# Rounding the output projection's first weights at steps 5, 8, 11, 14 and 19 of attention

### What is the reference?

```python
h = _rmsnorm(x, norm1_w[l])
u = jnp.einsum('bld,de->ble', h, w_in[l])
...
o_hg = _hgrn2_group(u_q, u_ff, u_fb, u_i, u_g, lb_all[0, l], lb_all[1, l], hg_norm_w[l])
o_att = _attention_group(a_q, a_k, a_v, q_norm_w[l], k_norm_w[l], att_norm_w[l])
mix = jnp.concatenate([o_hg, o_att], axis=-1)
x = x + jnp.einsum('ble,ed->bld', mix, w_out[l])
h2 = _rmsnorm(x, norm2_w[l])
gate, up = jnp.split(jnp.einsum('bld,df->blf', h2, w_gate_up[l]), 2, axis=-1)
x = x + jnp.einsum('blf,fd->bld', jax.nn.silu(gate) * up, w_down[l])
```

### What does the change do?

The rounding of pieces 0 and 1 moves from the ends of steps 2 and 3 to the ends of steps 5 and 8, that of piece 2 from ahead of step 6 to the end of step 11, that of piece 3 from ahead of step 12 to ahead of step 14, and that of piece 4 from ahead of step 16 to ahead of step 19. Piece 5 stays ahead of step 26, and pieces 6 and 7 behind the loop. GpSimd's code is not touched; its remainders follow the roundings.

```diff
@@ -1754,13 +1754,11 @@
                     t = s // 2 - 4
                     act.wait_ge(x_filled, filled(f"hg{t}"))
                     nc.scalar.activation(hg_T[0][:, :, t * P:(t + 1) * P], heads(ps_x[:, :]), ACT.Copy).then_inc(hg_hi, 1)
-                if s == 6:
-                    round_w_out(2)
-                if s == 12:
+                if s == 14:
                     act.wait_ge(q_prep["used"], OT)
                     act.wait_ge(hg_gated, OT)
                     round_w_out(3)
-                if s == 16:
+                if s == 19:
                     act.wait_ge(q_steps, QUERY_STEPS * OT)
                     round_w_out(4)
                 if s == 23:
@@ -1775,8 +1773,8 @@
                 if s in (0, 1):
                     act.wait_ge(hg_copied, s + 1)
                     nc.scalar.activation(squares[s][:, :], hg_sb[:, s, :], ACT.Square).then_inc(hg_squared, 1)
-                if s in (2, 3):
-                    round_w_out(s - 2)
+                if s in (5, 8, 11):
+                    round_w_out((s - 5) // 3)
             act.wait_ge(scored, TOTAL)
             round_w_out(BY_POOL)
             take_products(GROUPS - 1)
```

### What does the profiler show before the change?

The page is one execution under the profiler, slowest core; times in us unless marked ns, Lnnn a source line. Parts: engine busy times, 40 slices in busy tenths (PEclk is TensorE's granted clock), DMA queues, the critical chain, the costliest instruction groups (busy, mean ns, idle before and its releaser), DMA issues.

```text
span 668.1 us, 10930 instructions; the slowest of 8 cores (664.4 to 668.1 us)
## 1 busy us (share of the span) xinstructions
PE 642.2 (96%) x4376; PEld 581.5 (87%) x4376; DVE 385.2 (58%) x620; ACT 392.2 (59%) x556; POOL 252.1 (38%) x146
## 2 busy tenths in 40 slices
PE   7999999999999999999998999999999999999993
PEld 7997989998989898999766888788999999999992
DVE  4558666456665667668689887633543333333334
ACT  5586854575756567498457888936544433444423
POOL 1006304090909082000376020105355555555533
PEclk9999999999999999999999999999999999999997
DMA  7961422454545426149243011072376666666601
GB/s 202 312 233 43 152 94 80 116 173 124 166 124 165 141 88 186 38 131 314 62 127 95 1 53 42 1 250 66 131 201 187 192 180 186 192 183 186 192 3 63
DMA packets 29521, 91.44 MB, mean 137 GB/s; under 512 B 6240, under 2 KB 8416, under 8 KB 28128
## 3 DMA queue, kind: packets, MB, share of 16 engines
q1 hardware_dynamic: 29472, 90.76, 45.2%
HBM read 85.47 MB, written 5.28 MB: 136 GB/s over the span
## 4 chain that ended last, share of the span: by engine, by line
PE 50%; DVE 9%; ACT 4%; DMA 3%; issue 3%; POOL 1%; POOLq 1%; SPq 0%; DVEq 0%; ACTq 0%
PE ps_gu L83 6%; PE ps_gu L81 6%; PE ps_gu L82 6%; PE ps_pv L1600 4%; DMA w_raw<-in_w_halves 3%; PE ps_y L2233 3%; PE ps_y L2234 3%; PE ps_y L2235 3%; PE ps_max L1577 2%; PE ps_pv L1604 2%; PE ps_keys L1589 2%; PE ps_keys L1590 2%; DVE w_half_lo L808 1%; PE ps_value L82 1%; PE ps_value L83 1%
## 5 line engine op out<-in xcount | busy, mean ns | idle before, releaser
L2020 POOL TENSOR_TENSOR gu_lo<-w_chunk,gu_hi 128x1024 fp32r<-128x1024 f32 x44 | 106.4, 2439 | 90.7 <-ACT gu_hi L2038 90.7
L81 PE MATMUL ps_gu<-hT_hi,gu_hi 128*128 128x256 f32 (+1 forms) x368 | 103.9, 282 | 0.3 <-POOL gu_lo L2020 0.3
L83 PE MATMUL ps_gu<-hT_hi,gu_lo 128*128 128x256 f32 (+1 forms) x368 | 103.7, 282 | 0.0
L82 PE MATMUL ps_gu<-hT_lo,gu_hi 128*128 128x256 f32 (+1 forms) x368 | 103.0, 280 | 0.0
L81 PE MATMUL ps_gate<-hT_hi,w_half_hi 128*128 128x256 f32 x288 | 81.4, 282 | 0.0
L82 PE MATMUL ps_gate<-hT_lo,w_half_hi 128*128 128x256 f32 x288 | 81.0, 281 | 0.0
L83 PE MATMUL ps_gate<-hT_hi,w_half_lo 128*128 128x256 f32 x288 | 81.0, 281 | 0.0
L512 POOL TENSOR_TENSOR w_half_lo<-w_raw,w_half_hi 128x1024 fp32r<-128x1024 f32 x18 | 44.7, 2506 | 80.5 <-ACT w_half_hi L588 80.5
L82 PEld LDWEIGHTS ps_gu<-hT_lo,gu_hi 128*128 128x128 f32 x368 | 70.0, 190 | 0.9
L81 PEld LDWEIGHTS ps_gu<-hT_hi,gu_hi 128*128 128x128 f32 x368 | 69.2, 188 | 1.4 <-issue 0.7
L83 PEld LDWEIGHTS ps_gu<-hT_hi,gu_lo 128*128 128x128 f32 x368 | 69.0, 187 | 0.0
(11 more groups left out here) (300 smaller groups left out, 1715.0 us busy)
## 6 DMA issues: line engine op xcount, KB each, us to landing
w_chunk<-in_w_gate_up SPq DMA_DIRECT2D x44, 512.0 KB, 5.2
w_raw<-in_w_halves SPq DMA_DIRECT2D x32, 512.0 KB, 8.1
w_chunk<-in_w_down SPq DMA_DIRECT2D x22, 512.0 KB, 4.1
x_row<-in_x_slots SPq DMA_DIRECT2D x16, 512.0 KB, 4.8
xT<-in_xT_slots SPq DMA_DIRECT2D x6, 1024.0 KB, 10.1
w_raw<-in_first_steps SPq DMA_DIRECT2D x14, 384.0 KB, 7.8
w_out_raw<-in_w_out SPq DMA_DIRECT2D x8, 512.0 KB, 3.8
v_split_scratch<-v_stage SPq DMA_DIRECT2D x8, 260.0 KB, 2.9
```

The lines of the kernel that those rows point to most:

```text
L81: nc.tensor.matmul(out, s_hi(k), m_hi(k), start=(k == 0), stop=False)
L82: nc.tensor.matmul(out, s_hi(k), m_lo(k), start=False, stop=False)
L83: last = nc.tensor.matmul(out, s_lo(k), m_hi(k), start=False, stop=(k == steps - 1))
L2020: nc.gpsimd.tensor_sub(lo, raw[i % RING][:, :], f32(hi)).then_inc(lo_pool, 1)
```

### What were the times without the change?

| | before |
|---|---|
| median of 3 runs | 669.79 us |
| lowest, highest | 669.51, 683.83 us |
| profiled execution, its own time | 670.22 us |
| span in the profile, slowest core (6) | 668.1 us |
| spans of the 8 cores | 664.4 to 668.1 us |
| TensorE matmul busy | 642.2 us (96%) |
| VectorE busy | 385.2 us (58%) |
| ScalarE busy | 392.2 us (59%) |
| GpSimd busy | 252.1 us (38%) |

### What was expected?

The prediction took TensorE (96% busy) to bound the kernel, with VectorE setting the pace in attention's first steps. It summed 2.2 us of wait and 1.3 of clock, less 0.5 of price, to -3.0 us: 666.8 us, range 664.8 to 669.4.

### What happened to the run time?

The kernel now needs 0.65% less time.

| | before | after |
|---|---|---|
| median, 6 runs each on shared chips | 669.97 us | 666.27 us |
| profiled execution, its own time | 670.22 us | 664.86 us |
| spans of the 8 cores | 664.4 to 668.1 us | 660.2 to 662.8 us |
| attention's loop, first to last exponential's start | 90.7 to 91.7 us | 87.0 to 87.2 us in seven cores, 88.4 in core 1 |

The ratio of after to before is 0.9935, with a 95% interval of 0.992 to 0.995: about 4.4 us less (0.0065 x 670). The ratio goes by undisturbed runs; the plain medians hold disturbed ones as well, one before and two after. The loop is shorter by 3.1 to 4.6 us, core by core, 4.0 us on average, so all or nearly all of the gain lies in it. In core 1 after, TensorE's granted clock fell at the loop's start (0.66 from 344 to 349 us), which the other seven cores did not have.

A forecast was written before the change was run, and what follows sets the result against it.

The forecast's parts named there:

- The wait at step 4: Attention's step 4: GpSimd's two splits lengthen VectorE's remainder from 1.23 to 3.42 us; the change takes away 2.2 us of wait.
- The clock: Behind TensorE's 2.62 us wait, granted clocks of 0.92 and 0.73 cost 0.4 and 1.35 us; 1.3 us counted as gain.
- ScalarE's 2.1 us less: Steps 2 and 3 of attention: without the two roundings ScalarE gets 2.1 us less work there; no gain priced.
- The price of the moved splits: Later steps: a split alone lengthens a remainder by 0.4 us, and moved roundings may delay exponentials; 0.5 us taken off.
- The rounding at step 8: Step 8: the 1.04 us rounding meets a ScalarE gap of 0.34 us and may push one step by 0.4 us.
- The rival: The split after step 5 or 8 covers a whole remainder; wait and clock drop return, about 671.5 us; no separate chance given.

### Why was the prediction right in its direction and mechanism, and short in its size?

The prediction was 666.8 us, within 664.8 to 669.4, and the median came out at 666.27. The change took 0.65% off, about 4.4 us, where 3.0 us had been forecast.

Two kinds of subtraction meet here. A split is GpSimd's subtraction of 128 x 1024 that makes the remainder of an output weight; a remainder below is VectorE's, of the rounded probabilities. The loop's time runs from the start of the first exponential to that of the last.

**The main cause.** Before, GpSimd made two splits back to back, for 5.38 us, while VectorE had to normalise the recurrence and take the remainder of step 4. Both of VectorE's instructions read two tensors of on-chip memory, and each was held until the split then running had ended: 1.69 us for 0.69, and 3.42 us for 1.23. TensorE waited 2.62 us for the half maximum behind them. After the change these waits are gone and attention's loop runs over 87.2 us in place of 90.7 to 91.7. With a pair of such subtractions put back on GpSimd alone, the loop took 91.2 us and the ratio to before was 0.998; with GpSimd's splits alone moved behind the remainders of steps 5, 8 and 11, the ratio was 0.9956.

**The wait at step 4: right.** It was read as VectorE's, caused by GpSimd's pair, and the traces agree. Its size was taken too low. The sum recovered 2.2 us of wait out of 2.6, the excess of the long remainder. It left out the two normalisations, which became shorter by 1.0 us (1.69 to 0.69) and 0.77 us (1.46 to 0.69) at a place where VectorE had no idle time. The first stood ahead of the half maximum, so the whole wait vanished. The second stood behind it, beside the third split, and went with a second, short wait of TensorE: 0.31 us in core 0. That core kept its full clock, and its exponentials (start, duration, instruction) show what both were worth; steps 6, 7 and 8 before, then after:

```profile
359.10 1.00 ACT L1715 ACTIVATE probs<-ps_keys 128x1024 f32<-128x1024 f32 x1
365.03 1.02 ACT L1715 ACTIVATE probs<-ps_keys 128x1024 f32<-128x1024 f32 x1 [0.34 <-PE ps_keys L1590]
368.39 1.03 ACT L1715 ACTIVATE probs<-ps_keys 128x1024 f32<-128x1024 f32 x1 [1.24 <-PE ps_keys L1590]
...
359.56 1.00 ACT L1715 ACTIVATE probs<-ps_keys 128x1024 f32<-128x1024 f32 x1
362.60 1.03 ACT L1715 ACTIVATE probs<-ps_keys 128x1024 f32<-128x1024 f32 x1 [0.34 <-PE ps_keys L1590]
365.39 1.03 ACT L1715 ACTIVATE probs<-ps_keys 128x1024 f32<-128x1024 f32 x1 [0.67 <-PE ps_keys L1590]
```

From the first exponential to that of step 6 both kernels take 16.8 us. From step 6 to step 7 passed 5.93 us before and 3.04 us after, and from step 7 to step 8 3.36 us and 2.79 us: 2.9 and 0.6 us, and to the loop's end the difference stays at 3.5 us. TensorE's two waits are 2.65 and 0.31 us of it; the other 0.5 us show in no wait of their own, and where they went stays open.

**The clock: right in kind, the size a little high.** The prediction priced the slow stretch at 1.75 us, from granted clocks of 0.92 and 0.73 in two windows of 5 us, and counted 1.3 us of it. Every core of before waited 2.1 to 2.7 us for the half maximum, but three of them kept the full clock in the stretch behind it. Their loops took 90.65, 90.67 and 91.35 us (the last had a granted clock of 0.66 from 344 to 349 us, ahead of the wait); the five whose clock fell behind it took 91.5 to 91.7. The fall costs about 1.0 us and the waits 3.5 us (90.7 less 87.2). In core 6 of before the clock was 0.50 from 365 to 367 us, the lower of the two levels (1.2 and 2.4 GHz), and matmuls of 512 columns took 0.63 us where they take 0.40 at full clock:

```profile
366.85 0.63 PE L1589 MATMUL ps_keys<-q_turned_hi,k_turned 128*128 128x512 f32 x1
...
370.02 0.40 PE L1589 MATMUL ps_keys<-q_turned_hi,k_turned 128*128 128x512 f32 x1
```

The five cores whose clock fell do not have the second wait of 0.3 us, so part of the slow stretch took the place of time that the others stood idle. That would explain why the fall cost less than 1.75 us; no run tests it. The prediction also said that the clock should hold once the wait is under a microsecond. Behind step 4 it did, in all eight cores. It fell in one core after the wait of 1.0 us at the loop's start that before and after share, and that core's loop took 88.4 us.

**ScalarE's 2.1 us less: next to no part of the gain.** The prediction named it without a price. With the roundings left at steps 2 and 3 and only GpSimd's work moved, VectorE reached the remainder of step 5 after 16.74 us, against 16.60 us: 0.14 us for both. With GpSimd's splits moved behind the remainders and the roundings left, the exponential of step 14 came 0.3 us later than in the changed kernel, and before 3.5 us later.

**The price of the moved splits: the step that failed.** The prediction held that a split alone, begun as a remainder runs, lengthens it by only 0.4 us, from a row in which the split had in fact begun 1.95 us ahead of the remainder and was nearly done. What sets the cost is how much of the split is left when the remainder starts. The moved split of step 5 held the remainder of step 6 for 1.0 us (2.21 for 1.23). That cost TensorE nothing. The rounding at step 8, which was to push one exponential by 0.4 us, pushed that of step 9 by 0.2 us, and the next one made it up (in core 0, 3.45 and 2.57 us from one start to the next, where before it was 3.24 and 2.80). So the 0.5 us taken off for moved work was not lost. Against the forecast the sum is thus 3.5 for 2.2 us of wait, 1.0 for 1.3 us of clock and nothing for 0.5 us of price: 4.5 us for 3.0, where the times say 4.4.

**The rival was close.** It said that a split at step 5 might hold a whole remainder and bring the loss back, for 671.5 us. With the splits alone made to wait for the scores of steps 6, 9 and 12, this happened: a split that began 0.09 us ahead of the remainder of step 5 stretched it to 3.42 us, TensorE waited 1.5 us, and the ratio to before was 0.9985. In the changed kernel the order at that spot is the other way by 0.39 us (remainder at 357.00, split at 357.39), since ScalarE's rounding of the weight stands between the rounded probabilities, which release the remainder, and GpSimd's start. The prediction had no number for this margin, so that the change fell on its good side was in part luck.

The Trainium skill, page "SBUF — State Buffer", section "Who interferes with whom", states that a VectorE instruction with two inputs in that memory contends with a GpSimd instruction that reads it, that the pair of ports which the two share is an exclusive lock, and that the order of issue decides which of them blocks. The traces agree: in the run just told, the held remainder ended 1.08 us after GpSimd's subtraction (363.40 against 362.32), and in the changed kernel, where the remainder had begun first, it was the subtraction that took longer, 3.08 us for 2.5.

### What carries over to other kernels?

Ask of every GpSimd operation which VectorE instructions with two tensors in on-chip memory will start while it runs: the cost is the time left of the GpSimd operation at that moment, whatever the size of what is held. Place such work where VectorE has idle time behind it, keep its pieces apart (three in a row cost 0.6 us of the loop even there), and let it be released by something that comes after the start of the VectorE instruction that matters, not just ahead of it. When an experiment moves work and the time does not change, look in the trace for the same loss at the new place before you give the theory up.

### What did the runs show of the hardware?

- A held remainder ends a fixed time after GpSimd's subtraction: those of 128 x 1024 ended 1.07 to 1.09 us after the subtraction that held them (386.70 against 385.63 before, 361.56 against 360.47 after). The profile shows no idle time for it: their duration is the hold plus a little less than their own 1.23 us.
- The hold does not scale with what is held: a maximum over 128 x 4 took 2.39 us in place of 0.17.
- VectorE instructions that read the accumulators' memory, with at most one input elsewhere, were not held: half maxima beside a running split took 1.2 us as elsewhere, and the split of the recurrence's turned output 0.69 us while a GpSimd subtraction ran (from 375.50 to 378.02 in core 6 after).
- It works the other way as well: a GpSimd subtraction that began while a remainder ran took 3.08 us in place of 2.5.
- After waits of the same length (2.62 to 2.65 us) TensorE's granted clock fell in some cores and stayed in others (1.00 in core 0, 0.73 in core 6), a difference of 1.0 us between cores of one run. The wait of 1.0 us at the loop's start was followed by a fall in core 5 before and in core 1 after, and in no other core of these two; in core 1 it cost 1.2 us (88.4 for 87.2).
